# Input in two column halves around the first weight panel, other parameters after the fourth

## The diff under test

The input is loaded in two halves of 512 columns. The order of the transfers becomes: eight rows of the first norm, input half 0, weight panel 0, input half 1, panels 1 to 3, all other parameters. TensorE first transposes the eight norm rows, and then the input blocks, each into a bank of its own. ACT and DVE take evacuations, `xH`, `xL` and the split of panel 0 in one interleaved order. The other parameters are transposed after tile 1 of the first stage and copied by DVE in panel step 2; ScalarE waits for them at the end of the stage. ScalarE also has one small activation ahead of its first evacuation. At the end of the kernel the semaphores `gain_row` and `rows_pool` are replaced by further counts of `x_rest` and `zeroed`.

```diff
@@ load_panels
-                    if j in then:
+                    if isinstance(i, int) and j in then:
                         then[j]()
...
+        def first_norm_sp(sp):
+            sp.dma_start(stage[0:KD, 0, :], A["ffn1_norm"].rearrange("a (r c) -> (a r) c", c=P)).then_inc(sem("norm_staged"), 16)
+
...
+                if name == "ffn1_norm":
+                    continue
...
         def load_pe(pe):
             pe.wait_ge(sem("const"), NCONST)
-            pe.wait_ge(sem("x_landed"), 16)
+            pe.wait_ge(sem("norm_staged"), 16)
+            turn(pe, bank[0][:, 0:KD], stage[0:KD, 0, :], KD).then_inc(sem("par_turned"), 1)
             for k in range(KD):
-                if k >= 4:
-                    pe.wait_ge(sem("h_act" if k % 2 == 0 else "h_dve"), (k - 4) // 2 + 1)
+                if k == 0:
+                    pe.wait_ge(sem("par"), 1)
+                    pe.wait_ge(sem("x_landed"), 16)
+                elif k == 4:
+                    pe.wait_ge(sem("x_rest"), 16)
                 for t in range(TT):
-                    last = turn(pe, bank[4 + k % 4][:, t * P:(t + 1) * P], rows[:, t, k * P:(k + 1) * P])
+                    last = turn(pe, bank[k][:, t * P:(t + 1) * P], rows[:, t, k * P:(k + 1) * P])
                 last.then_inc(sem("x_turned"), 1)
-            pe.wait_ge(sem("par_staged"), 16 * NPAR_DMA)
+
+        def params_pe(pe):
+            pe.wait_ge(sem("par_staged"), 16 * (NPAR_DMA - 1))
+            pe.wait_ge(sem("norm_staged"), 16)
+            pe.wait_ge(sem("h_act"), KD // 2)
+            pe.wait_ge(sem("h_dve"), KD // 2)
             for t in range(NPT):
                 k = min(P, NPAR - t * P)
-                last = turn(pe, bank[t // 4][:, t % 4 * P:t % 4 * P + k], stage[0:k, t, :], k)
+                last = turn(pe, bank[4 + t // 4][:, t % 4 * P:t % 4 * P + k], stage[0:k, t, :], k)
             last.then_inc(sem("par_turned"), 1)
-            pe.wait_ge(sem("h_dve"), KD // 2)
+
+        def h_act(act, k):
+            act.wait_ge(sem("x_turned"), k + 1)
+            nc.scalar.activation(hT[:, k, :], bank[k][:], ACT.Copy).then_inc(sem("h_act"), 1)
+
+        def h_dve(dve, k):
+            dve.wait_ge(sem("x_turned"), k + 1)
+            nc.vector.tensor_copy(hT[:, k, :], bank[k][:]).then_inc(sem("h_dve"), 1)
 
         def load_act(act):
             act.sem_inc(sem("evac_act"), CREDIT_EV)
-            for k in range(0, KD, 2):
-                act.wait_ge(sem("x_turned"), k + 1)
-                nc.scalar.activation(hT[:, k, :], bank[4 + k % 4][:], ACT.Copy).then_inc(sem("h_act"), 1)
+            act.wait_ge(sem("const"), NCONST)
+            nc.scalar.activation(gain4[:, 0:1], eps[:], ACT.Copy).then_inc(sem("warm"), 1)
+            act.wait_ge(sem("par"), 1)
+            for first in (0, 4):
+                h_act(act, first)
+                x_hi(act, 0, first, h_loaded(first))
+                if first == 0:
+                    split_first(act, "ffn0_up")
+                x_hi(act, 0, first + 1, h_loaded(first + 1))
+                h_act(act, first + 2)
+                x_hi(act, 0, first + 2, h_loaded(first + 2))
+                x_hi(act, 0, first + 3, h_loaded(first + 3))
 
         def load_dve(dve):
             dve.sem_inc(sem("evac_dve"), CREDIT_EV)
             dve.sem_inc(sem("pe_segment"), CREDIT_PE)
             dve.sem_inc(sem("cv_prod"), CREDIT)
-            for k in range(1, KD, 2):
-                dve.wait_ge(sem("x_turned"), k + 1)
-                nc.vector.tensor_copy(hT[:, k, :], bank[4 + k % 4][:]).then_inc(sem("h_dve"), 1)
             dve.wait_ge(sem("par_turned"), 1)
+            nc.vector.tensor_copy(par[:, 0:KD], bank[0][:, 0:KD]).then_inc(sem("par"), 1)
+            dve.wait_ge(sem("par"), 1)
+            for first in (0, 4):
+                h_dve(dve, first + 1)
+                x_lo(dve, 0, first)
+                if first == 0:
+                    lo_first(dve, "ffn0_up")
+                h_dve(dve, first + 3)
+                for k in range(first + 1, first + 4):
+                    x_lo(dve, 0, k)
+
+        def params_dve(dve):
+            dve.wait_ge(sem("par_turned"), 2)
             for t in range(0, NPT, 4):
+                first = KD if t == 0 else 0
                 n = min(4 * P, NPAR - t * P)
-                nc.vector.tensor_copy(par[:, t * P:t * P + n], bank[t // 4][:, 0:n]).then_inc(sem("par"), 1)
-            dve.wait_ge(sem("par"), -(-NPT // 4))
+                nc.vector.tensor_copy(par[:, t * P + first:t * P + n], bank[4 + t // 4][:, first:n]).then_inc(sem("par"), 1)
+            dve.wait_ge(sem("par"), NPAR_READY)
             nc.vector.tensor_tensor(gain4[:], par[:, PAR_AT["final_norm"][0]:PAR_AT["final_norm"][0] + KD],
                                     par[:, PAR_AT["norm_mix_2"][0]:PAR_AT["norm_mix_2"][0] + KD], ALU.mult)\
               .then_inc(sem("gain4"), 1)
+
+        NPAR_READY = 1 + -(-NPT // 4)
 
 
...
+        @nc_block.sync
+        def _(sp):
+            def x_in(half):
+                f = slice(half * S, half * S + S)
+                sp.dma_start(rows[:, :, f], A["x"][0, :, f].rearrange("(t p) c -> p t c", p=P))\
+                  .then_inc(sem("x_rest" if half else "x_landed"), 16)
+            first_norm_sp(sp)
+            x_in(0)
+            load_panels(sp, "ffn0_up", {0: lambda: x_in(1), 3: lambda: (load_sp(sp), small_in(sp))})
+            for s in plan.order[1:]:
...
         def _(act):
             load_act(act)
-            act.wait_ge(sem("par"), -(-NPT // 4))
-            for k in range(KD):
-                x_hi(act, 0, k, h_loaded(k))
-                if k == 1:
-                    split_first(act, "ffn0_up")
             dense_act(act, "ffn0_up", up_evac_act, lambda: g_first_act(act, 0), late=4, hook=lambda: rstd_act(act, 0),
                       extra={(0, 0): lambda: [square(act, 0, k, h_loaded(k)) for k in range(4)],
                              (0, 1): lambda: [square(act, 0, k, h_loaded(k)) for k in range(4, KD)]})
+            act.wait_ge(sem("par"), NPAR_READY)
             down_act(act, 0)
...
         def _(dve):
             load_dve(dve)
-            for k in range(KD):
-                x_lo(dve, 0, k)
-                if k == 1:
-                    lo_first(dve, "ffn0_up")
-            dense_dve(dve, "ffn0_up", up_evac_dve, lambda: g_first_dve(dve, 0), late=4, hook=lambda: norm_dve(dve, 0))
+            dense_dve(dve, "ffn0_up", up_evac_dve, lambda: g_first_dve(dve, 0), late=4, hook=lambda: norm_dve(dve, 0),
+                      extra={(0, 2): lambda: params_dve(dve)})
...
         def _(pe):
             load_pe(pe)
-            dense_pe(pe, "ffn0_up", after={2: lambda: norm_pe(pe, 0)})
+            dense_pe(pe, "ffn0_up", after={1: lambda: params_pe(pe), 2: lambda: norm_pe(pe, 0)})
```

More of the change, by code:

```diff
@@ L2739, in result_dve @@
             dve.wait_ge(sem("rms"), 18)
-            dve.wait_ge(sem("gain_row"), 16)
+            dve.wait_ge(sem("x_rest"), 32)
             for t in range(TT):
@@ L2751, in result_pool @@
         def result_pool(pool):
-            pool.wait_ge(sem("gain_row"), 16)
+            pool.wait_ge(sem("x_rest"), 32)
             for n, t in enumerate(BY_POOL):
@@ L2755, in result_pool @@
                 nc.gpsimd.tensor_tensor(rows[:, t, S:D], rows[:, t, S:D], gain_row[:, S:D], ALU.mult)\
-                  .then_inc(sem("rows_pool"), 1)
+                  .then_inc(sem("zeroed"), 1)
         def gain_row_sp(sp):
             sp.wait_ge(*g_ready(3, NF - 1))
-            sp.dma_start(gain_row, bass.AP(A["final_norm_2"].tensor, 0, [[0, P], [1, D]])).then_inc(sem("gain_row"), 16)
+            sp.dma_start(gain_row, bass.AP(A["final_norm_2"].tensor, 0, [[0, P], [1, D]])).then_inc(sem("x_rest"), 16)
         def result_sp(sp):
@@ L2766, in result_sp, with small_in @@
                 if t in BY_POOL:
-                    sp.wait_ge(sem("rows_pool"), t - 1)
+                    sp.wait_ge(sem("zeroed"), 3 + t - 1)
                 sp.dma_start(out[0, t * P:(t + 1) * P, :], rows[:, t, :]).then_inc(sem("stored"), 16)
             sp.wait_ge(sem("stored"), 16 * TT)
[L2772 to L2778, removed]
+        def small_in(sp):
             for i, name in enumerate(("gdn_A_log", "gdn_dt_bias")):
@@ L2785, in _, with h_loaded @@
                   .then_inc(sem("gate_landed"), 16)
-            for s in plan.order:
+        def h_loaded(k):
+            return (sem("h_act" if k % 2 == 0 else "h_dve"), k // 2 + 1)
+        @nc_block.sync
[8 more added lines that the diff above has]
+            for s in plan.order[1:]:
                 load_panels(sp, s.name, {3: lambda: rel_sp(sp), 5: lambda: w1_sp(sp, 0)} if s.name == "kv_f" else {})
```

## The computation

```python
def rmsnorm(x, w, eps=NORM_EPS):
    xf = x.astype(jnp.float32)
    y = xf * lax.rsqrt(jnp.mean(xf * xf, axis=-1, keepdims=True) + eps)
    return (y * w.astype(jnp.float32)).astype(x.dtype)

def swiglu_ffn(x, w_in, w_out):
    gate, up = jnp.split(x @ w_in, 2, axis=-1)
    return (jax.nn.silu(gate) * up) @ w_out
...
        h = h + 0.5 * swiglu_ffn(rmsnorm(h, ffn1_norm[layer]), ffn1_w_in[layer], ffn1_w_out[layer])
...
    return rmsnorm_2(h, final_norm)
```

## Where the time went without the edit

| | before |
|---|---|
| median of three runs | 2572.44 us (2571.98 to 2574.49) |
| profiled execution, its own time | 2577.67 us |
| its span | 2575.9 us |
| granted TensorE clock, mean | 0.981 |
| PE busy | 2471.8 us, 96% |
| DVE, ACT, POOL busy | 52%, 37%, 6% |
| chain that ended last | PE 85%; DVE 7%; ACT 6%; issue 2% |
| moved by DMA | 215.81 MB, mean 84 GB/s |

### One profiled run, no edit

How to read it: one execution, slowest core, us unless ns; L and a number is a source line. 1 busy time by engine, 2 the same in 40 slices (tenths; PEclk the granted TensorE clock), 3 DMA queues, 4 the chain that set the end, 5 groups by cost and what they waited for, 6 DMA issues and landing times.

```text
span 2575.9 us, 32379 instructions
## 1 busy us (share of the span) xinstructions
PE 2471.8 (96%) x12362; PEld 1996.1 (77%) x12362; DVE 1336.0 (52%) x2050; ACT 965.7 (37%) x1469; POOL 148.2 (6%) x130
## 2 busy tenths in 40 slices
PE   7999998989989999999989999999999888999999
PEld 6888876679778888876867788878887557788887
DVE  4444336665454344346754766643535773566633
ACT  4222237532333223244323433432324663433323
POOL 2000001013010000030000100000110000000000
PEclk9999999999999999999999999999999899999999
DMA  4333232220223333231112233222843102233321
GB/s 136 97 98 98 93 88 72 68 66 1 66 74 97 93 95 96 92 87 54 40 53 66 80 98 98 90 98 90 167 139 96 44 15 66 82 98 98 98 90 74
DMA packets 310738, 215.81 MB, mean 84 GB/s; under 512 B 40905, under 2 KB 294364, under 8 KB 310632
## 3 DMA queue, kind: packets, MB, share of 16 engines
q1 hardware_dynamic: 307368, 200.40, 27.1%
q0 software_dynamic: 3264, 13.94, 1.6%
HBM read 212.17 MB, written 8.44 MB: 86 GB/s over the span
## 4 chain that ended last, share of the span: by engine, by line
PE 85%; DVE 7%; ACT 6%; issue 2%; DMA 0%; POOL 0%; POOLq 0%; DVEq 0%; ACTq 0%
PE bank L505 16%; PE bank L507 16%; PE bank L506 16%; PE bank L691 6%; PE bank L689 6%; PE bank L690 6%; PE bank L864 2%; ACT arena L2634 1%; PE bank L2467 1%; DVE wL L410 1%; ACT wH L382 1%; PE bank L2060 1%; DVE arena L2558 1%; PE bank L1552 1%; PE bank L1566 1%
## 5 line engine op out<-in xcount | busy, mean ns | idle before, releaser
L505 PE MATMUL bank<-xH,wH 128*128 128x512 f32 (+2 forms) x1992 | 795.7, 399 | 30.3 <-DVE wL L410 14.0
L507 PE MATMUL bank<-xH,wL 128*128 128x512 f32 (+2 forms) x1992 | 782.0, 393 | 0.0
L506 PE MATMUL bank<-xL,wH 128*128 128x512 f32 (+2 forms) x1992 | 781.7, 392 | 0.0
L410 DVE TENSOR_TENSOR wL<-raw,wH 128x1024 fp32r<-128x1024 f32 (+2 forms) x365 | 452.2, 1239 | 554.2 <-ACT wH L382 553.6
L382 ACT ACTIVATE wH<-raw 128x1024 fp32r<-128x1024 f32 (+2 forms) x365 | 378.9, 1039 | 819.1 <-PE bank L507 397.5
L505 PEld LDWEIGHTS bank<-xH,wH 128*128 128x128 f32 (+2 forms) x1992 | 371.5, 187 | 132.9 <-issue 34.0
L506 PEld LDWEIGHTS bank<-xL,wH 128*128 128x128 f32 (+2 forms) x1992 | 372.0, 187 | 86.5 <-issue 5.3
L507 PEld LDWEIGHTS bank<-xH,wL 128*128 128x128 f32 (+2 forms) x1992 | 371.7, 187 | 86.4 <-issue 1.2
L691 PE MATMUL bank<-g_hi,wL 128*128 128x512 f32 x704 | 280.0, 398 | 0.0
L689 PE MATMUL bank<-g_hi,wH 128*128 128x512 f32 x704 | 277.6, 394 | 1.2 <-DVE wL L410 1.2
L690 PE MATMUL bank<-g_lo,wH 128*128 128x512 f32 x704 | 277.1, 394 | 0.0
(11 more groups left out here) (336 smaller groups left out, 2708.4 us busy)
## 6 DMA issues: line engine op xcount, KB each, us to landing
raw<-in_ffn_w_in SPq DMA_DIRECT2D x88, 512.0 KB, 3.8
raw<-in_w_up SPq DMA_DIRECT2D x88, 512.0 KB, 3.8
raw<-in_ffn_w_out SPq DMA_DIRECT2D x44, 512.0 KB, 3.4
raw<-in_w_down SPq DMA_DIRECT2D x44, 512.0 KB, 3.5
raw<-in_w_mix_in SPq DMA_DIRECT2D x28, 512.0 KB, 3.9
raw<-in_gla_w_in SPq DMA_DIRECT2D x16, 384.0 KB, 3.3
raw<-in_w_kv_shared SPq DMA_DIRECT2D x12, 512.0 KB, 6.8
rel_wide<-rel_rows POOLq DMA_DIRECT2D x12, 512.0 KB, 11.0
```

Of the source, the lines that this page charges most:

```text
L410: nc.vector.tensor_tensor(wL[:, h, 0:n], raw[:, k, 0:n], wH[:, h, 0:n].bitcast(F32), ALU.subtract)\
L505: pe.matmul(o, wh, xa, start=a, stop=False)
L506: pe.matmul(o, wh, xb, start=False, stop=False)
L507: last = pe.matmul(o, wl, xa, start=False, stop=z)
```

## Timing with the edit

Run time stayed within half a per cent, down by 0.17%.

| | before | after |
|---|---|---|
| median, timed side by side | 2574.51 us (2570.40 to 2578.38, 22 runs) | 2569.82 us (22 runs) |
| ratio after to before | | 0.9983, 95% interval 0.9977 to 0.9990 |
| profiled execution, its own time | 2577.67 us | 2568.74 us |
| its span | 2575.9 us | 2567.0 us |
| granted clock, mean | 0.981 | 0.982 |

The account below looks back on a forecast made before the run. A chain of waits, not TensorE, was taken to bound the start. First tile 6.5 to 8 us earlier, 0.5 us returned by parameter transposes, up to 0.5 us of GpSimd wait: net about 7 us, giving 2565.5 us (2562.8 to 2569.0).

Parts of the forecast that it names:

- the transposes' part of the sum: Start of the kernel: TensorE turns four column blocks until about 10 us, waits for the rest and ends at 13 to 14 us.
- The times of the transfers: Input loading: first half lands near 6.3 us, about 2.5 us earlier; first panel near 8.5 us, second half near 11 us.
- The rate behind it: DMA queue at the start: nothing moved in the first 1.9 us, then about 420 GB/s.
- The first tile was to end at 19 to 20.5 us: First stage: first tile ends near 19 to 20.5 us against about 26.9, so 6.5 to 8 us gained.
- DVE's last low part of the activations: First stage: DVE has about 9.5 us of work from 8.4 us; last low ready near 18 us, against 23.4 before.
- The five transposes of the other parameters: First stage: the five parameter transposes move between tiles and return 0.5 us of the gain.
- GpSimd was to hold the norm matmul: First stage: GpSimd's sum ends near 30.3 us, just when TensorE comes to the norm matmul: up to 0.5 us of wait.
- "Net about 7 us, kept to the end.": Whole kernel: the start's net gain of about 7 us stays to the end, as nothing changes there.

## Review

### Why the prediction was partly wrong

The forecast was 2565.5 us, in a range of 2562.8 to 2569.0 us; measured were 2569.82 us. The direction was right and the time was outside the range, 4.3 us above the forecast. The forecast took 6.9 us from a base of 2572.44 us, the median of three runs; over 22 runs the base was 2574.51 us, 2.1 us higher. The start gave 5.46 us at the norm matmul of the first stage and not 6.9 (1.4 us). The medians show 4.7 of these 5.46 us (0.8 us), but that last part hangs on one run: without the run of 8109.8 us the median is 2568.79 us, 5.7 us below the base and just inside the range. The gain by the ratio, 4.4 us with an interval of 2.6 to 5.9 us, lies in the range of gains that the forecast allowed (3.4 to 9.6 us). So the largest part of the miss was the base; the mechanism that failed is the transposes' part of the sum, below.

**The main cause.** The first stage runs 5.46 us ahead because ACT and DVE form the first operands while TensorE still transposes. With the transfers of the changed kernel and the engines' old order (all evacuations, then the operands) the norm matmul, the mark behind the third tile, came at 37.18 us instead of 32.30 (37.76 before), and the kernel took 2574.68 us against 2574.31 us before (ratio 0.999 to 1.001): all but 0.6 us of the start's gain was gone. Of these 4.88 us, 3.28 are the later start of the first product (18.14 instead of 14.86 us) and 1.60 the first tile, in which eight products ran at the low clock after TensorE had waited 3.26 us. With the new order and the input in one transfer the norm matmul came at 34.52 us, with the halves at 32.30 us. So the halves bring 2.2 us, but only where ACT and DVE can use early blocks: on the kernel before, the halves alone moved it from 37.76 to 38.19 us, and the time was 2575.75 against 2575.19 us (ratio 0.9990 to 1.0009). The parts do not add up: the halves pay only beside the new order of the engines. With panel 0 behind both halves the mark came at 33.46 us, so its place between them is worth 1.2 us. The move of the parameters was not undone by itself in the changed kernel; that it is needed is argued from the kernel before, where ACT waited for the norm's gains, which every operand needs, until 15.91 us.

**The times of the transfers** were forecast well: first half near 6.3 us (landed at 6.62), second near 11 (transposed from 11.18). The rate behind it was read too high at one place: the slice from 1.9 to 3.75 us shows 238 GB/s, and only the two after it about 420.

**The transposes were to end at 13 to 14 us and ended at 14.85.** This is the mechanism that failed. The forecast counted the wait for the second half, but its 13 to 14 us leave only 2 to 3 us for the second 16 transposes, about the rate of before, where the clock had risen on the way. With a wait of 0.79 us between the two runs of 16 they took 3.65 and 3.67 us, both at the low clock. With four transposes that nobody reads in that wait the second run took 2.15 us and the norm matmul came at 31.58 instead of 32.30 us, so this step cost 0.72 us of the 1.4 us missing at the start. Three profiled executions with the wait show 3.67 or 3.68 us; four in which the 32 block transposes ran unbroken took 5.34 to 5.76 us for all.

TensorE's rates show which clock it is: in the changed kernel the second product of the first tile follows the first after 0.43 us, those later in the tile follow one another after 0.23 us. Of the Trainium skill, the page "TensorE: Matmul & The Clock Gate", Part 1, gives 426.7 ns start to start at 1.2 GHz and 215.7 ns at 2.4 GHz for 512 columns; the trace agrees on the first and is some 5% slower on the second (24 products of a tile in 5.44 us, 227 ns each).

**The first tile was to end at 19 to 20.5 us, 6.5 to 8 us earlier.** It ended at 20.6 instead of 26.9 us, 6.3 us earlier. DVE's last low part of the activations was ready at 18.13 us, as forecast (near 18), but it did not set the end: TensorE began at 14.86 us and had 24 products to do without a gap. With the transposes 1.5 us quicker (the wait filled) DVE did come into the path, with the low part of the second panel, which held the second tile's first product until 19.56 us; so only 0.72 of the 1.5 us reached the norm matmul.

**The five transposes of the other parameters, moved behind the second tile, were to take back 0.5 us and took 0.8**: 0.59 us of their own, and 0.2 us since the product behind them took 0.43 instead of 0.23 us. It is one product only; those after it take 0.23 us again.

**GpSimd was to hold the norm matmul for up to 0.5 us and did not.** Its sum of squares ended at 30.99 us, 1.3 us ahead. The forecast's own figures (30.3 us for the sum, about 30.8 for the norm matmul) gave no wait either.

**"Net about 7 us, kept to the end."** The work behind the first stage is the same, but the step from one start to one total was too sure. In the two profiles the lead of 5.46 us had shrunk to 5.04 us at 530 us and to 4.58 us at 1980 us, and the stretch of equal work between 380 and 530 us took 148.8 us before, 149.3 and 149.4 us in two executions of the changed kernel and between 146.3 and 151.2 us in its variants; the granted clock in it was 0.99 in the shortest and 0.94 in the longest. The same program was profiled at spans of 2567.0 and 2571.8 us. The start differed by 0.32 us; the four attention intervals took 88.8 us in one (1976.54 to 2065.32 us) and 93.3 us in the other (1978.87 to 2072.14 us), with 0.93 and about 0.9 of the clock granted in the rounds. These two lengths of a round are not tied to the change: rounds of 24.1 us stand in four of the eight profiles, one of them of the kernel before with the input split alone, and rounds of 25.2 to 25.3 us in the other four. The 21 undisturbed runs form two groups, eleven at 2567.1 to 2568.8 and ten at 2570.9 to 2573.5 us, with mean clocks of 0.982 to 0.985 and 0.980 to 0.982. The forecast's range of 6 us around a base of three runs left little room for that. The same page of the Trainium skill says that the number of matmuls at the low clock when a kernel starts varies from run to run; here the start differed by those 0.32 us, with one more product at the low clock in the second execution. No run here shows what decides the larger differences later. Whether the total keeps all of the 5.46 us stays open: the interval of the ratio (2.6 to 5.9 us) holds both 5.46 and 4.58 us.

### What to carry to other kernels

Bringing the input earlier paid here only where the engines between it and the first product could start on a part of it. Look at the order of ACT and DVE as well as of the queue: one run with the old engine order and the new transfers tells the two apart. A wait of TensorE ahead of the first products costs twice, its own length and the products at the low clock behind it (3.28 and 1.60 us here). When a load is split, count the low clock on both sides of the wait it opens on TensorE. A gain of 0.2% at the start is read at a mark early in the trace, since the totals of one program can differ by as much.

### What the runs showed of the hardware

- A wait of 0.79 us between two runs of 16 transposes kept the second at the low clock: 3.67 us, against 2.15 us with the wait filled by four transposes that nobody reads.
- The clock column shows 1.00 for the first 20 us of the changed kernel's profile, while transposes take 3.65 us for 16. At the start of a trace the duration of known matmuls, not the column, tells the clock.
- Each issue costs the queue's engine time: with the input in two transfers instead of one ahead of the parameters, panel 0 was issued at 12.97 instead of 12.31 us.
- After TensorE had waited 3.26 us the second product still took 0.24 us, and the eight behind it 0.41 to 0.43 us: the clock fell after the work had begun again.
- One program, two executions: attention rounds of 24.1 us at a granted clock of 0.93, and of 25.3 us at about 0.9.
